# A two-layer hybrid decoder step: attention's transposes moved from TensorE to DMA, and another token split in the down projection

## The edit

The identity products, and the copies of their results out of PSUM, are gone. In their place SyncE issues, after each half of a unit's exponentials, a transposing DMA from SBUF to SBUF of 128 partitions by 1,024 bf16 values, two a unit. The sums with ones go to the PSUM bank that held the transposes, and tiles rotate over four banks instead of three while attention runs. The down projection no longer uses the token groups of the other stages: on even cores its equal pair is 464 and 464 columns wide and the rest 136; on odd cores the pair is 498 and 498, the rest 128 in layer 0 and none in layer 1. Some tables are loaded by layer into the attention area to make room.

```diff
+        d1 = (256, (256 + nt) // 2, nt)
+        d0 = (128, 128 + d1[1] - d1[0], 128 + 2 * (d1[1] - d1[0]), nt)
+        return Geo(h, nm, h + nm, nt, 128, 0, [g0, g1], g0 + [(0, 128)], [[(0, 512)] + g0[1:], g0], [spans(d0), spans(d1)])
     g = [(256, 640), (640, 1024), (1024, nt)]
-    return Geo(h, nm, h + nm, nt, 256, 128, [g, g], g, [g, g], (0, 1), 2)
+    d = spans((256, 720, 1184, nt))
+    return Geo(h, nm, h + nm, nt, 256, 128, [g, g], g, [g, g], [d, d])
...
         for u in range(nu + 2):
             if u < nu:
                 scores(u, 0)
+                step("transp", l=l, u=u, j=0)
                 yield
-            if 1 <= u <= nu:
-                transp(u - 1, 0)
             if u >= 2:
                 pv(u - 2)
             yield
             if u < nu:
                 scores(u, 1)
+                step("transp", l=l, u=u, j=1)
             if u >= 2:
                 pv_out(u - 2)
             yield
-            if 1 <= u <= nu:
-                transp(u - 1, 1)
-                yield
...
-        gi = geo.REST
-        lo, hi = GRP[l][gi]
-        for mi, bank in ((0, 7), (1, 0)):
+        for lo, hi in DN[l][2:]:
+            for mi, bank in ((0, 7), (1, 0)):
...
-        ctr["ring"] = 3
         step("vrow", l=l)
         side.append(attention(l))
-        nun = 2 * len(range(R0, NP, 128)) * 4 + 14
+        nun = 2 * len(range(R0, NP, 128)) * 3 + 12
...
-        elif s.kind == "transp":        # tensor_program
-            gp, q0, nq = s.arg
-            w.wait_ge(K.vev, "ident")
-            if s.free is not None:
-                w.wait_ge(*s.free)
-            for ch in range(2):
-                kk = 128 if ch == 0 else nq
-                for j in range(4):
-                    i = (j // 2) * 4 + (j % 2) * 2 + s.j
-                    o = (ch * 4 + j) * 128
-                    w.wait_ge(K.aatt, ("e", l, s.u, i))
-                    mm = e.transpose(out=tb[0:kk, o:o + nq], in_=O.P[0:nq, s.u % 2, i, ch * 128:ch * 128 + kk],
-                                     identity=M.ident_b[0:nq, 0:nq])
-            mm.then_inc(*K.att.did(("t", l, s.u, s.j)))
...
+        elif s.kind == "transp":        # sync_program
+            done = (K.pt1 if s.j else K.pt0)[s.u % 2]
+            w.wait_ge(K.aatt, ("e", l, s.u, 4 * s.j + 3))
+            if s.u > 1:
+                w.wait_ge(K.att, ("den", l, s.u - 2))
+            e.dma_start(out=O.PT[:, s.u % 2, 2 * s.j:2 * s.j + 2].rearrange("p j a c q -> p (j a c) q"),
+                        in_=O.P[:, s.u % 2, 4 * s.j:4 * s.j + 4, :].rearrange("p i k -> p (i k)"), transpose=True).then_inc(*done.did((l, s.u)))
```

More of the change, by code:

```diff
@@ L36, with spans @@
          [8, 9, 10, 11, 0, 1, 2, 3, 4, 5, 6, 7], [12, 13, 14, 15, 8, 9, 10, 11]]
-Geo = collections.namedtuple("Geo", "H NM NP NT BASE XB GRP XLD KG PAIR REST")
+Geo = collections.namedtuple("Geo", "H NM NP NT BASE XB GRP XLD KG DN")
+def spans(at):
+    return list(zip(at, at[1:]))
 def geometry(half):
@@ L55 @@
 XGW = [max(g.GRP[0][i][1] - g.GRP[0][i][0] for g in GEO) for i in range(3)] + [128]
+DNW = max(g.DN[l][0][1] - g.DN[l][0][0] for g in GEO for l in range(2))
 NSLOT = 4
@@ L63 @@
 OUTW = 384
-SCW = 420
+SCW = 416
 KB = 6
@@ L117 @@
 SIXTEENS = ("ident sk skd prat dtab kcT veff vrow pw cw psc stc stp lnp fcw stf spill oconv opool oks offno").split()
-FAMILIES = dict(slab0=NSLOT, slab1=NSLOT, xp=len(XPIECES), xt=NCH, g=2, okp=2, ovp=2, offnt=2, oy=NOUT)
+FAMILIES = dict(slab0=NSLOT, slab1=NSLOT, xp=len(XPIECES), xt=NCH, g=2, okp=2, ovp=2, offnt=2, oy=NOUT, pt0=2, pt1=2)
 Counts = collections.namedtuple("Counts", ONES + SIXTEENS + list(FAMILIES))
 Mem = collections.namedtuple(
-    "Mem", "xT X H slab scr ident_f ident_b oned_b oned_f eps lnp lna cw fcw psc pw sk nsk skd prat stc stp stf fst cst small rden rstd TS PS PSB")
-Over = collections.namedtuple("Over", "G V K P PT S kcT veff dtab onerow V0 dP dPT scra pst scra0")
+    "Mem", "xT X H slab scr ident_f ident_b oned_b oned_f eps lnp lna cw fcw psc pw sk nsk skd stc stf fst cst small rden rstd TS PS PSB")
+Over = collections.namedtuple("Over", "G V K P PT S kcT veff dtab onerow V0 dP dPT scra pst stp prat scra0")
 Slab = collections.namedtuple("Slab", "n slot half ncol")
@@ L174, in overlay @@
     G, V, Kt = put([16, 256]), put([11, 256], BF16), put([2, max(g.NT for g in GEO)], BF16)
-    Pt, PTt, St = put([2, 8, 256], BF16), put([2, 2, 2, 4, 128], BF16), put([8, 256])
+    Pt, PTt, St = put([2, 8, 256], BF16), put([2, 4, 2, 2, 128], BF16), put([8, 256])
     kcT, veff, dtab = put([NS, 2, 128], BF16), put([NS, 256], BF16), put([128])
-    onerow, V0 = put([128], BF16), put([11, 256], BF16)
+    onerow, V0 = put([128], BF16), put([10, 256], BF16)
     dP, dPT = put([128], BF16), put([64], BF16)
@@ L180, in overlay @@
     scra = [put([SCW]) for _ in range(NOV)]
-    pst = put([4, 75])
-    return Over(G, V, Kt, Pt, PTt, St, kcT, veff, dtab, onerow, V0, dP, dPT, scra, pst, scra0)
+    pst, stp, prat = put([4, 75]), put([4, 60]), put([64])
+    return Over(G, V, Kt, Pt, PTt, St, kcT, veff, dtab, onerow, V0, dP, dPT, scra, pst, stp, prat, scra0)
 def make_plan(half, K, slabs, scra0):
     geo = GEO[half]
-    H, NP, NT, BASE, GRP, KG = geo.H, geo.NP, geo.NT, geo.BASE, geo.GRP, geo.KG
+    H, NP, NT, BASE, GRP, KG, DN = geo.H, geo.NP, geo.NT, geo.BASE, geo.GRP, geo.KG, geo.DN
     LB = (NT - 1) // 128
@@ L306, in scores @@
             bank_free[5] = (K.vatt, ("s", l, u, hf * 4 + 3))
-        def transp(u, ab):
-            step("transp", l=l, u=u, j=ab, arg=units[u], free=bank_free.get(6))
-            bank_free[6] = (K.aatt if ab else K.vatt, ("cp", l, u, ab))
         def pv(u):
-            step("pv", l=l, u=u, arg=units[u], free=(bank_free.get(7), bank_free.get(3)))
+            step("pv", l=l, u=u, arg=units[u], free=(bank_free.get(7), bank_free.get(6)))
             bank_free[7] = (K.vatt, ("o", l, u))
-            bank_free[3] = (K.aatt, ("ln", l, u))
+            bank_free[6] = (K.aatt, ("ln", l, u))
         def pv_out(u):
@@ L555, in down_block @@
                     weight_sums(l, b, i + 1, ["W3"])
-        for bank, last in ((2, "dg1"), (3, "dg2"), (1, "off2"), (0, "dg2"), (4, "dg3"), (5, "dg3"), (6, "dg4")):
+        for bank, last in ((2, "dg2"), (3, "dg2"), (1, "off2"), (0, "dg2"), (4, "dg3"), (5, "dg3"), (6, "dg4")):
             bank_free[bank] = (K.vev, (last, l, b, i))
-        gi = geo.REST
-        lo, hi = GRP[l][gi]
-        for mi, bank in ((0, 7), (1, 0)):
[L561 to L566, removed]
+        for lo, hi in DN[l][2:]:
+            for mi, bank in ((0, 7), (1, 0)):
+                m = 2 * i + mi
+                key = ("dn", l, b, m)
+                step("dn", key=key, slab=sl, mcol=mi, lo=lo, hi=hi, bank=bank, free=bank_free.get(bank), l=l, b=b, t=m)
+                bank_free[bank] = (K.vev, key)
+        slab_done[sl.slot] = (K.tile, key)
+        tick()
+        tick()
         release()
@@ L713, in layer @@
                     for c in range(2 * (p - jj), 2 * (p - jj) + 2):
-                        for gi in geo.PAIR:
+                        for gi in range(2):
                             step("pre", l=l, j=c, gi=gi)
@@ L721, in layer @@
             if b < 3:
-                if half:
+                if len(DN[l]) == 2:
                     step("ssum", l=l, b=b)
@@ L792, in pair @@
     def pair(self, l):
-        return [self.geo.GRP[l][gi] for gi in self.geo.PAIR]
+        return self.geo.DN[l][0:2]
     def skew(self, l, i, off):
@@ L834, in fcw @@
     def fcw(self, l, tix, k):
-        return self.M.fcw[:, tix, l * 3 + k:l * 3 + k + 1]
+        return self.M.fcw[:, tix, k:k + 1]
     def ln(self, l, c, which):
@@ L958, in tensor_program @@
                 w.wait_ge(*s.free)
-            if s.gi == 2:
+            if s.kind == "dn" or s.gi == 2:
                 w.wait_ge(K.vev, ("sffn", l, b))
@@ L972, in tensor_program @@
                 w.wait_ge(*s.free)
-            if half:
+            if len(core.geo.DN[l]) == 2:
                 w.wait_ge(K.vev, ("ssum", l, b))
@@ L982, in tensor_program @@
                     w.wait_ge(K.vev, ("W1", l, b, i))
-                    w.wait_ge(K.vev, ("h", l, b, k, core.geo.PAIR[0]))
+                    w.wait_ge(K.vev, ("h", l, b, k, 2))
                     lhsT, rhs = core.w1(b)[:, k, 128:256], core.H(k1, lo0, hi0)
@@ L990, in tensor_program @@
                     w.wait_ge(K.vev, ("W1", l, b, i))
-                    w.wait_ge(K.vev, ("h", l, b, KB + k, core.geo.PAIR[1]))
+                    w.wait_ge(K.vev, ("h", l, b, KB + k, 2))
                     lhsT, rhs = core.w1(b)[:, k, 0:128], core.H(k2, lo1, hi1)
@@ L1045, in tensor_program @@
                 kv = 2 * gp + ab
[L1046 to L1049, removed]
+                w.wait_ge(K.pt0[s.u % 2], (l, s.u))
+                w.wait_ge(K.pt1[s.u % 2], (l, s.u))
                 for ch in range(2):
@@ L1053, in tensor_program @@
                     vt = O.V0 if ch == 0 else O.V
[L1054 to L1057, removed]
```

(38 more changed lines are left out.)

43 lines of the change are left out of this document (7 added, 36 removed).

## The program it belongs to

```python
def _layer(x, ...):
    z = x @ w_in                                   # q k v, gate and conv inputs, pool input
    a = sliding-window attention of q, k, v, with bias by distance and sinks
    c = gb * dwconv3(gc * h)
    pm = pool_mix(pin)
    x = LN(alpha * x + concat(a, c, pm) @ w_o)
    hc = dwconv3(x @ w_up)                         # (tokens, 2 * 5632)
    g, val = split(hc)
    x = LN(alpha * x + (silu(g) * val) @ w_down)

def _sink_attend(q, k, v, ...):
    s = q k^T * scale + bias, masked
    p = exp(s - m)
    p = p / (sum(p) + exp(sink - m))
    return p v
```

## Where the time went without the edit

| | before |
|---|---|
| median of 3 runs | 2740.95 us (2739.05 to 2744.88) |
| the profiled execution, its own time | 2741.45 us |
| its span, slowest core (core 6) | 2739.9 us |
| spans of even cores 0, 2, 4, 6 | 2735.0, 2739.2, 2738.1, 2739.9 us |
| spans of odd cores 1, 3, 5, 7 | 2733.2, 2733.6, 2734.1, 2733.4 us |
| TensorE (PE) busy | 2661.1 us, 97% |
| VectorE (DVE), ScalarE (ACT), GpSimd (POOL) busy | 1709.6, 965.3, 790.8 us |
| mean granted clock of TensorE | 0.991 to 0.994 |
| DMA moved | 238.13 MB, mean 87 GB/s |

### Profiler output for the unedited kernel

The page is one execution under the profiler, slowest core; times in us unless marked ns, Lnnn a source line. Parts: engine busy times, 40 slices in busy tenths (PEclk is TensorE's granted clock), DMA queues, the critical chain, the costliest instruction groups (busy, mean ns, idle before and its releaser), DMA issues.

```text
span 2739.9 us, 52027 instructions; the slowest of 8 cores (2733.2 to 2739.9 us)
## 1 busy us (share of the span) xinstructions
PE 2661.1 (97%) x18188; PEld 1691.4 (62%) x18188; DVE 1709.6 (62%) x3616; ACT 965.3 (35%) x2069; POOL 790.8 (29%) x923
## 2 busy tenths in 40 slices
PE   6999999999999999999999999999999999999995
PEld 4655656666666666666565566566666666666663
DVE  0375467668667756765615754766765676667556
ACT  1575046440232033103636730654303311330236
POOL 2221064015102500440733012720250043015226
PEclk9999999999999999999999999999999999999998
DMA  9613823544433544353383255344453344434433
GB/s 155 121 32 68 198 44 74 95 85 74 85 70 64 93 78 74 61 100 64 75 227 55 47 149 111 63 78 78 77 96 65 73 71 89 78 58 83 84 57 130
DMA packets 79756, 238.13 MB, mean 87 GB/s; under 512 B 9308, under 2 KB 23908, under 8 KB 78948
## 3 DMA queue, kind: packets, MB, share of 16 engines
q0 software_dynamic: 61136, 190.24, 39.7%
q1 hardware_dynamic: 18356, 44.47, 4.7%
HBM read 406.04 MB, written 21.30 MB: 156 GB/s over the span
## 4 chain that ended last, share of the span: by engine, by line
PE 88%; DVE 4%; issue 3%; ACT 3%; DMA 1%; POOL 1%; DVEq 0%; POOLq 0%; ACTq 0%
PE ps L907 55%; PE ps L1005 12%; PE ps L964 9%; PE ps L943 4%; PE ps L952 3%; PE ps L922 1%; PE ps L1035 1%; DMA X<-xg 1%; DVE scr L1534 1%; PE ps L887 1%; PE ps L1060 1%; PE ps L1020 1%; ACT X L1245 1%; DVE scr L1537 1%; PE ps L1066 0%
## 5 line engine op out<-in xcount | busy, mean ns | idle before, releaser
L907 PE MATMUL ps<-X,slab 128*128 128x386 bf16 (+3 forms) x10752 | 1648.7, 314 | 6.7 <-DVE scr L1537 3.5
L907 PEld LDWEIGHTS ps<-X,slab 128*128 128x128 bf16 x10752 | 1035.4, 97 | 602.4 <-issue 28.4
L1183 ACT ACTIVATE scr<-ps,fcw_s 128x384 f32<-128x384 f32 (+1 forms) x528 | 290.8, 552 | 930.5 <-PE ps L907 929.8
L1534 DVE SCALAR_TENSOR_TENSOR scr<-ps,fcw_s,scr 128x384 f32<-128x384 f32 (+1 forms) x528 | 307.6, 583 | 300.2 <-ACT scr L1183 299.8
L1537 DVE SCALAR_TENSOR_TENSOR scr<-ps,fcw_s,scr 128x384 f32<-128x384 f32 (+1 forms) x528 | 309.1, 585 | 57.8 <-DVE scr L1534 3.7
L1503 DVE TENSOR_TENSOR xT<-xT,ps 128x768 f32<-128x768 f32 x288 | 267.4, 951 | 66.4 <-PE ps L1005 56.8
L964 PE MATMUL ps<-H,slab 128*128 128x296 bf16 (+1 forms) x1920 | 273.3, 299 | 0.0
L1666 POOL DMA_DIRECT2D slab<-w_up x88 | 47.9, 544 | 724.6 <-PE ps L907 676.6
L964 PEld LDWEIGHTS ps<-H,slab 128*128 128x128 bf16 x1920 | 185.8, 98 | 79.0 <-issue 4.5
L1544 DVE TENSOR_TENSOR H<-scr 128x384 bf16<-128x384 f32 (+1 forms) x264 | 161.1, 610 | 94.6 <-ACT scr L1201 64.3
L1218 ACT ACTIVATE scr<-xT 128x384 bf16<-128x384 f32 (+1 forms) x192 | 93.9, 495 | 209.8 <-DVE xT L1423 85.7
(11 more groups left out here) (204 smaller groups left out, 2369.6 us busy)
## 6 DMA issues: line engine op xcount, KB each, us to landing
slab<-w_up POOLq DMA_DIRECT2D x176, 512.0 KB, 7.0
slab<-w_dn POOLq DMA_DIRECT2D x96, 384.0 KB, 5.7
slab<-w_in POOLq DMA_DIRECT2D x56, 512.0 KB, 9.0
slab<-w_o POOLq DMA_DIRECT2D x32, 512.0 KB, 8.0
xT<-xr SPq DMA_DIRECT2D x16, 532.0 KB, 13.9
xT<-spill SPq DMA_DIRECT2D x16, 532.0 KB, 13.6
slab<-w_dl POOLq DMA_DIRECT2D x16, 512.0 KB, 6.8
spill<-xT SPq DMA_DIRECT2D x2, 3072.0 KB, 19.0
```

What stands on the lines that cost most here:

```text
L907: mm = e.matmul(PSB[s.bank][:, 0:n], lhsT=core.weights(s.slab, k, s.mcol * 128, 128), rhs=core.X(k, s.lo, s.hi), start=(k == 0), stop=(k = ...
L1183: e.activation(out=M.scr[s.buf][:, 0:m], in_=PSB[s.bank][:, 0:m], func=AF.Copy, scale=core.fcw(l, PR0[s.b] + s.j + s.t * NPAIR, 0)).then_i ...
L1534: e.scalar_tensor_tensor(out=cvt[:, 0:m], in0=ps[:, 1:1 + m], scalar=core.fcw(l, tix, 1), in1=cvt[:, 0:m], op0=ALU.mult, op1=ALU.add).then ...
```

## Expected

TensorE was taken to bound the kernel where the change acts. The terms summed as 2741 - 38 (transposes) - 5 (idle) - 2 (split) + 7 (new waits) = 2703 us, with a range of 2680 to 2742.

## Measured

New time over old: 1.0083, so slower.

The changed kernel took 2767.3 us (median of 6), against 2741.84 us for the kernel before in the same comparison. The ratio is 1.0083, 95% interval 1.0069 to 1.0096: slower by 0.8%, where 2703 us was forecast. Even cores now span 2757 to 2767 us, odd ones 2742 to 2748 us, and the mean granted clock of TensorE fell from 0.991-0.994 to 0.983-0.986.

The account below looks back on a forecast made before the run.

Parts of the forecast that it names:

- What bounds the kernel: Attention and down projection: TensorE limits, busy 203.1 of 210 us in attention; work taken off shortens the span without new waits.
- The identity products, 38 us off TensorE's busy time: Attention: removing 576 transposes of about 67 ns on an even core saves 39 us, say 38.
- 5 us of the 8.4 us of idle time ahead of the identity products: Attention: TensorE's 8.4 us idle before the transposes, mostly for ScalarE's exponentials, should partly go; 5 us taken.
- The split of the tokens in the down projection, -2 us within +4 to -10: Down projection, even cores: new split nearly neutral, +4 to -10 us over 48 blocks, -2 taken; short products about 70 ns.
- 7 us for new waits: Attention: products with V need a DMA after the exponentials, and slab loads share the engines; 7 us added.
- The strongest way to the other side, 2768 us: Attention: transfers slow, or slowing slabs; 2 us wait in 36 units adds 72 us. Slower by over 0.2%: chance 0.15.

## Looking back

### Why the prediction was wrong

**The main cause.** The work that was taken off TensorE was real, but attention lost its slack in two places at once, and TensorE paid with idle time and then with half its clock. First, the 72 transposing transfers of a core share the DMA engines with the loads of the weight slabs: from 236 to 242 us they moved 0.10 MB in 395 packets against 1.13 MB in 311 of the slabs. With the slab loads thin they land in about 3 us, but behind full slabs in up to 18.4 us, and the products with V wait for them (25.8 us on core 4). Second, the steps of an attention unit are dealt out in turns between the tiles of the projections, and a unit now takes three turns where it took four. Without the turn of the second set of identity products, two sets of scores can follow each other with no tile between, and TensorE waits for VectorE to empty their banks (24.1 us on core 4, before 2.1 us). The granted clock in the attention stretches fell from 0.99-1.00 to 0.92-0.93. With slab loads cut to a sixteenth in those stretches and four turns a unit put back, the changed kernel took 2696.4 us; as it was, 2767.3 us. On core 4 these two edits together took 48 us of idle time and 26 us of busy time off TensorE, for the same matmuls. With only the thin loads the kernel took 2735.4 us, with only the four turns 2740.1 us, against 2741.8 us before the change.

**What bounds the kernel: right.** The prediction had TensorE as the limit in both places and said that work taken from it pays as long as no new wait replaces it. With both edits, and so without most of the new waits, the change is worth 45 us against the kernel before.

**The identity products, 38 us off TensorE's busy time: right in size.** No run isolates them. With both edits core 4 is busy 2615.1 us, against 2658.6 us before, 43.5 us less. By the traces the new split is worth some 7 us of that, so some 37 us are left for the identity products.

**5 us of the 8.4 us of idle time ahead of the identity products: wrong.** Those waits went, but others came in their place. Even with both edits TensorE is idle 77.8 us on core 4, against 79.5 us before: 1.7 us less, since the scores then wait 7.9 us for VectorE and not 2.1. In the changed kernel as it was, idle time grew by 46 us there.

**The split of the tokens in the down projection, -2 us within +4 to -10: about right, somewhat small.** Its 136-column products took 59 ns each, the column rate of long ones, and not the 70 ns guessed from the identity products. One output tile of a block went from 9.85 to 9.64 us. With the old split put back the kernel took 2769.1 against 2767.3 us; the traces of core 4 give 3.1 and 3.6 us for the two layers. It had no part in the loss. That 38 + 5 + 2 us is just the 45 us that both edits uncover is in part luck: the 5 was too much and the 2 too little.

**7 us for new waits: the step that failed.** The two new kinds of wait alone came to 50 us on core 4 (25.8 for transfers, 24.1 of scores for VectorE), and the slower clock to some 26 to 32 us more (26 by the busy time, 32 by the granted clock). Three things were passed over. No landing time of a transfer entered the sum; it had only the mean load of the DMA engines, 37%, where what counts is whether a slab load is in the queue at that moment: the loads of two slabs, queued from 225.55 us, held a transfer for 18.44 us. The diff showed the steps of a unit going from four turns to three, and the prediction never asked what that does to the two PSUM banks of the scores, which VectorE must empty in between. And a wait was priced at its own length, without the slower matmuls after it: 16 matmuls that take 2.77 us took 4.71 us behind a gap of 4.83 us.

**The strongest way to the other side, 2768 us: the number came true by luck, with another mechanism.** It supposed that transfers are slow or slow the slabs, and that each of 36 units waits 2 us. In fact only six waits for a transfer stand in the trace of core 4, of up to 6.9 us. The three turns, which the sentence did not name, were worth about as much (27 us) as the late transfers (32 us). The traffic itself was not it. In a kernel whose products read the probabilities untransposed, the transfers issued with nobody waiting for them gave 2764.9 us, and no transfers at all 2770.8 us.

**What stays open.** The loss divides between the two waits only roughly. In the mean over the even cores thin loads alone took off 31 us and four turns alone 27 of the 65 us that both took off, over the odd cores 15 and 33 of 54; the 5 to 7 us that remain belong to neither alone. In the kernel without transfers the scores waited 39.5 us for VectorE, but there ScalarE also waited 91.8 us in the two layers for the products with V and with ones, so that kernel doesn't price the three turns by themselves.

### What to carry to other kernels

When a step moves from the limiting engine to a DMA queue, look at what else is in the queues at the moment of issue, not at their mean load, and compare the consumer's distance with the landing time behind the largest load (18.4 us here, with the consumer due about 14 us after the issue). When instructions are taken out of a hand-interleaved schedule, keep their turn unless the trace shows that the neighbours don't need it: one empty turn a unit was worth 27 us here. Look at all cores and not only at one: with thin loads the odd cores set the time, and with four turns the even ones. Price an idle gap of TensorE of several microseconds at more than its length, as the matmuls behind it may run at half the clock.

### What the runs showed of the hardware

- A transposing transfer from SBUF to SBUF of 128 x 1,024 bf16 (256 KB) landed in 3.0 us at the least and 3.1 us in the median when the slab loads were thin (5.4 us at the most), and in 4.0 us in the median and 18.4 us at the most among full slab loads. The Trainium skill, in "Advanced Engine Details and Errata", section "X-Bar Transpose (TRN2)", expects 350 to 400 GB/s of such transfers. From issue to landing 3.0 us for 262144 bytes is 87 GB/s, and while two transfers ran without slab loads, between 217 and 225 us, the DMA engines moved 223 GB/s at the most. Both are below what the Trainium skill expects.
- Between 236 and 242 us the queue of the slabs moved 1.13 MB in 311 packets and that of the transfers 0.10 MB in 395: there small packets lost against large ones in bytes, not in number. From 229 to 231 us it was 0.33 MB in 95 packets against 0.07 MB in 282.
- The transfers cost the slab loads little: an input slab's load landed in 11.5 us in the median after and 9.0 us before, and TensorE's waits for slabs on core 4 went from 13.8 to 15.7 us, of which the first load of the kernel has 13.6 and 13.7.
- TensorE's granted clock in the attention stretches was 0.99-1.00 with 13 to 15 us of idle time in all, and 0.92-0.93 with 58 us. Behind gaps of 3.06 and 4.83 us the granted clock was 0.50 from 244 to 248 us (1.2 GHz for 2.4), and 16 matmuls took 4.71 for 2.77 us. The Trainium skill, in "TensorE: Matmul & The Clock Gate", Part 1 (The HAM clock gate), gives 1.2 GHz for an idle TensorE and 2.4 GHz for a busy one, and the trace agrees.
- Matmuls of 136 columns with a new weight tile each ran at 59 ns, as fast per column as those of 384.
